# Decode states of a gated linear attention layer: worked off in four pairs between the convolution's units

**Trace summary.** The page is one execution under the profiler, slowest core; times in us unless marked ns, Lnnn a source line. Parts: engine busy times, 40 slices in busy tenths (PEclk is TensorE's granted clock), DMA queues, the critical chain, the costliest instruction groups (busy, mean ns, idle before and its releaser), DMA issues.

```text
span 953.0 us, 12598 instructions
## 1 busy us (share of the span) xinstructions
PE 820.6 (86%) x5330; PEld 662.4 (70%) x5330; DVE 295.9 (31%) x511; ACT 237.8 (25%) x347; POOL 75.6 (8%) x112
## 2 busy tenths in 40 slices
PE   4999979999889999999999989993899968878740
PEld 3899979999647999999999989992333323323210
DVE  5421242576432516111146552235000000000007
ACT  5423332454301222332231220140211211111102
POOL 3000000000131000000000000021011110010003
PEclk9999989999888999999999999995899998989975
DMA  7412211111256222222214228039899999999826
GB/s 200 130 46 87 90 44 47 42 45 45 89 158 215 60 77 89 89 88 91 88 45 168 70 104 310 1 140 408 322 403 410 409 410 409 407 409 405 327 93 234
DMA packets 86755, 173.99 MB, mean 183 GB/s; under 512 B 10946, under 2 KB 55490, under 8 KB 86132
## 3 DMA queue, kind: packets, MB, share of 16 engines
q1 hardware_dynamic: 81444, 161.51, 46.8%
q0 software_dynamic: 5264, 11.81, 3.2%
HBM read 162.77 MB, written 17.86 MB: 190 GB/s over the span
## 4 chain that ended last, share of the span: by engine, by line
PE 69%; DMA 13%; SPq 8%; DVE 4%; ACT 3%; issue 2%; POOL 1%; POOLq 0%; DVEq 0%; ACTq 0%
PE ps L1501 51%; DMA wgu<-w_up 9%; PE ps L1772 7%; SPq L381 6%; SPq L386 2%; PE ps L1789 2%; PE ps L1626 1%; PE ps L1634 1%; PE ps L1591 1%; DMA xin<-x_sample 1%; DMA xg<-moe_rows,slots 1%; PE ps L1710 1%; PE ps L1605 1%; PE ps L1603 1%; PE ps L1602 1%
## 5 line engine op out<-in xcount | busy, mean ns | idle before, releaser
L1501 PE MATMUL ps<-xh,wh 128*128 128x288 f32 x832 | 180.7, 299 | 3.8 <-ACT hist L769 2.0
L1501 PE MATMUL ps<-xh,wl 128*128 128x288 f32 x832 | 179.3, 297 | 0.0
L1501 PE MATMUL ps<-xl,wh 128*128 128x288 f32 x832 | 179.3, 298 | 0.0
L1772 PE MATMUL ps<-wgu,gx 128*64 128x512 f32 x512 | 128.9, 661 | 28.9 <-DMA wgu<-w_up 27.8
L976 DVE TENSOR_TENSOR wl<-raw,wh 128x2048 fp32r<-128x2048 f32 x36 | 82.9, 2302 | 202.0 <-ACT wh L678 201.9
L1501 PEld LDWEIGHTS ps<-xh,wh 128*128 128x128 f32 x832 | 135.2, 190 | 4.7 <-issue 2.4
L1501 PEld LDWEIGHTS ps<-xh,wl 128*128 128x128 f32 x832 | 135.3, 190 | 0.0
L1501 PEld LDWEIGHTS ps<-xl,wh 128*128 128x128 f32 x832 | 135.2, 190 | 0.0
L1772 PEld LDWEIGHTS ps<-wgu,gx 128*64 128x64 f32 x512 | 43.5, 152 | 112.8 <-issue 111.3
L678 ACT CAST wh<-raw 128x2048 fp32r<-128x2048 f32 x36 | 68.6, 1905 | 51.3 <-PE ps L1501 50.0
L1445 DVE TENSOR_TENSOR hm<-si,ps 128x256 f32<-128x256 f32 x16 | 6.7, 421 | 227.7 <-ACT si L911 227.7
(11 more groups left out here) (289 smaller groups left out, 966.1 us busy)
## 6 DMA issues: line engine op xcount, KB each, us to landing
wgu<-w_gate SPq DMA_DIRECT2D x32, 1024.0 KB, 14.5
wgu<-w_up SPq DMA_DIRECT2D x32, 1024.0 KB, 20.5
wd<-w_down SPq DMA_DIRECT2D x32, 1024.0 KB, 20.2
raw<-w_in SPq DMA_DIRECT2D x26, 1024.0 KB, 5.3
raw<-w_gla_out SPq DMA_DIRECT2D x4, 1024.0 KB, 5.0
raw<-w_o SPq DMA_DIRECT2D x4, 1024.0 KB, 5.0
y<-moe_results SPq DMA_DIRECT2D x4, 1024.0 KB, 7.9
xin<-x_prompt SPq DMA_DIRECT2D x4, 512.0 KB, 6.5
```

Source lines behind the costliest of these rows:

```text
L1501: last.append(mm(out, left(a, k), right(b, k, o), start=k == 0 and n == 0, stop=k == k_tiles - 1 and n == 2))
L1772: ins = mm(ps[half * B:(half + 1) * B, bank, :].rearrange("t (n c) -> t n c", n=2), x[:, k, half * B:(half + 1) * B], w[half][:, :, :].rea ...
```

**Starting point.**

| | before |
|---|---|
| time, median of 3 runs | 953.66 us (952.41 to 954.95) |
| the profiled execution: time, span | 954.81 us, 953.0 us |
| TensorE (PE) busy | 820.6 us, 86% of the span |
| VectorE (DVE) / ScalarE (ACT) / GpSimd (POOL) busy | 31% / 25% / 8% |
| share of the chain that ended last | TensorE 69%, DMA 13%, VectorE 4%, ScalarE 3% |
| mean granted TensorE clock | 0.928 |

**Task.**

```python
def gla(q, k, v, log_a, s0):          # per sequence; a chunk is 32 prompt tokens or the 8 new ones
    ...
    def step(S, inp):
        q_i, k_i, v_i, d_i = inp
        o = jnp.einsum('bthd,bhdv->bthv', q_i, S)
        S = S * jnp.exp(d_i)[..., None] + jnp.einsum('bthd,bthv->bhdv', k_i, v_i)
        return S, o
    ...
def mixer(...):
    cb, cc, ch, q, k, v, g, a_lr, ga, gb = jnp.split(xn @ w_in, splits, axis=-1)
    z, conv_new = short_conv(cc * ch, conv_state, w_conv)
    y_a = (cb * z) @ w_conv_out
    ...
    o, S = gla(hd(q, GLA_DK), hd(k, GLA_DK), hd(v, GLA_DV), hd(log_a, GLA_DK), gla_state)
    o = rmsnorm(o, gla_norm) * jax.nn.silu(hd(g, GLA_DV).astype(jnp.float32))
    y_b = o.astype(xn.dtype).reshape(B, L, GLA_HEADS * GLA_DV) @ w_gla_out
    m = jax.nn.sigmoid(ga) * y_a + jax.nn.sigmoid(gb) * y_b
    return m @ w_o, conv_new, S.astype(gla_state.dtype)
```

**Patch.** The eight sequences become four pairs (s, s + 4). The state matmuls go into `decode_step`, called after each of the convolution's units 2 to 9: an even step makes a pair's output and the update of two heads, an odd step the update of the other two. Each matmul writes (output) or reads (update) a tile of 32 tokens, one for each of the pair's halves, where there was one tile of 64. Two pairs of buffers are used in turn. SyncE loads pairs 0 and 1; GpSimd stores all pairs and loads pairs 2 and 3. VectorE's updates (`new_state`) are placed between its convolution operations, and the normalization of the decode output between ScalarE's. The waits for all stores move from the convolution's start to behind it.

```diff
-        s0 = [sb("s0a", [P, H, DV], at=zone_b - 4 * H * DV), sb("s0b", [P, H, DV], at=zone_z + 4 * H * DV), S]
+        sa = [sb(f"sa{i}", [P, H, DV], at=None if i else s1) for i in range(2)]
+        sb_ = [sb("sb0", [P, H, DV], at=zone_b - 4 * H * DV), S]
+        state = [sa, sb_]
...
+        def load_states(eng, d):
+            for half, s in enumerate((d, d + DB // 2)):
+                eng.dma_start(state[d % 2][half][:, :, :], st_in[s]).then_inc(st_load[d], 16)
+        def store_states(eng, d):
+            eng.wait_ge(st_ready, 2 * d + 2)
+            for half, s in enumerate((d, d + DB // 2)):
+                eng.dma_start(st_out[s], state[d % 2][half][:, :, :]).then_inc(st_store, 16)
...
 # SyncE
+            load_conv(G_CONV + 2)
+            sp.wait_ge(gla_in, NPT + 1)
+            load_states(sp, 0)
             sp.wait_ge(s_ready, NPT + 1)
             sp.dma_start(gla_prompt_new[0, 0].rearrange("h d v -> d h v"), S[:, :, :]).then_inc(out_done, 16)
-            for s in range(DB):
-                sp.wait_ge(st_ready, s + 1)
-                sp.dma_start(st_out[s], s0[s % 3][:, :, :]).then_inc(st_store, 16)
-                if s + 3 < DB:
-                    sp.wait_ge(st_store, 16 * (s + 1))
-                    sp.dma_start(s0[s % 3][:, :, :], st_in[s + 3]).then_inc(st_load[s % 3], 16)
-            for g in range(G_CONV + 2, G_GA):
-                sp.wait_ge(lo_ready, g - 1)
-                load(g % 2, win[:, :, conv[g - G_CONV]:conv[g - G_CONV] + 256])
+            load_conv(G_CONV + 3)
+            sp.wait_ge(sg_ready, 2 * NPT + 1)
+            sp.wait_ge(kv_full, NPT)
             sp.wait_ge(out_done, 16)
+            load_states(sp, 1)
+            for g in range(G_CONV + 4, G_GA):
+                load_conv(g)
...
 # GpSimd
+            for d in range(DB // 2):
+                if d >= 2:
+                    pool.wait_ge(dkv_full, 2 * d - 2)
+                pool.tensor_scalar(ksm[d % 2][0:ND, :, :], kt[0:ND, :, :], inpair[:, d:d + 1], None,
                                    ALU.mult).then_inc(km_ready, 1)
+                if d >= 1:
+                    store_states(pool, d - 1)
+                    if d + 1 < DB // 2:
+                        pool.wait_ge(st_store, 32 * d)
+                        load_states(pool, d + 1)
...
+            store_states(pool, DB // 2 - 1)
...
 # ScalarE
-            act.wait_ge(o_full, 1)
-            act.wait_ge(dkv_full, DB)
-            normed_output(NPT)
-            act.wait_ge(st_store, 16 * DB)
             for t in range(2):
...
                 high((g0 + 1) % 2, (g0 + 1) // 2 + 1)
+                if t:
+                    act.wait_ge(o_full, 1)
+                    act.wait_ge(dkv_full, DB)
+                    normed_output(NPT)
...
+            act.wait_ge(cs_full, 1)
+            copy(cso[:, :], ps[0:2 + 2 * DB, TB, :]).then_inc(cso_ready, 1)
+            act.wait_ge(st_store, 16 * DB)
...
 # VectorE
+            def new_state(step):
+                d, h0 = step // 2, step % 2 * 2
+                dve.wait_ge(dkv_full, step + 1)
+                dve.wait_ge(st_load[d], 32)
+                for half, s in enumerate((d, d + DB // 2)):
+                    st = state[d % 2][half]
+                    for hd in (h0, h0 + 1):
+                        ins = stt(st[:, hd, :], st[:, hd, :], eb[:, hd, s * DS + DS - 1:s * DS + DS],
+                                  ps[:, TB + half, (hd % 2) * DV:(hd % 2 + 1) * DV], ALU.mult, ALU.add)
...
-            dve.wait_ge(st_store, 16 * DB)
-            dve.wait_ge(o_full, 1)
             for t in range(2):
+                if t:
+                    new_state(4)
+                    new_state(5)
                 for u in range(2):
...
                         low((g0 + 1) % 2, (g0 + 1) // 2 + 1)
+                    new_state(6 * t + u)
                 for u in range(2):
...
                     tt(zl[:, ct, :], tmp[u][:, :], zh[:, ct, :].bitcast(F32), ALU.subtract).then_inc(z_ready, 1)
+                    if t == 0:
+                        new_state(2 + u)
...
 # TensorE
-            for s in range(DB):
-                pe.wait_ge(st_load[s % 3], 16 * (s // 3 + 1))
-                for hd in range(H):
-                    ins = mm(ps[0:ND, UB + hd // 2, (hd % 2) * DV:(hd % 2 + 1) * DV], qm[:, s, hd, :],
-                             s0[s % 3][:, hd, :], start=False, stop=s == DB - 1, skip_group_check=True)
...
-                pe.wait_ge(km_ready, s + 1)
-                if s:
-                    pe.wait_ge(st_ready, s)
-                for hd in range(H):
-                    ins = mm(ps[:, TB + hd // 2, (hd % 2) * DV:(hd % 2 + 1) * DV], ksm[s % 2][0:ND, hd, :],
-                             v[0:ND, NPT, hd * DV:(hd + 1) * DV], start=True, stop=True)
+            def decode_step(step):
+                d, h0 = step // 2, step % 2 * 2
+                if step % 2 == 0:
+                    pe.wait_ge(gla_in, NPT + 2)
+                    pe.wait_ge(st_load[d], 32)
+                    for hd in range(H):
+                        for half in range(2):
+                            toks = slice(half * ND // 2, (half + 1) * ND // 2)
+                            ins = mm(ps[toks, UB + hd // 2, (hd % 2) * DV:(hd % 2 + 1) * DV], qm[:, d, hd, toks],
+                                     state[d % 2][half][:, hd, :], start=False, stop=d == DB // 2 - 1,
+                                     skip_group_check=True)
+                    if d == DB // 2 - 1:
+                        ins.then_inc(o_full, 1)
+                    pe.wait_ge(km_ready, d + 1)
+                if step:
+                    pe.wait_ge(st_ready, step)
+                for hd in (h0, h0 + 1):
+                    for half in range(2):
+                        toks = slice(half * ND // 2, (half + 1) * ND // 2)
+                        ins = mm(ps[:, TB + half, (hd % 2) * DV:(hd % 2 + 1) * DV], ksm[d % 2][toks, hd, :],
+                                 v[toks, NPT, hd * DV:(hd + 1) * DV], start=True, stop=True)
                 ins.then_inc(dkv_full, 1)
...
             for g in range(G_CONV, G_GA):
                 pe.wait_ge(lo_ready, g + 1)
                 for u in range(2):
                     free(u, N_CONV // 2 + g - G_CONV)
                     feature_unit(g % 2, u, u, X).then_inc(w_used if u else unit_full, 1)
+                    unit = 2 * (g - G_CONV) + u
+                    if unit == 0:
+                        decode_scores()
+                    elif unit == 1:
+                        decode_within()
+                    elif unit < DB + 2:
+                        decode_step(unit - 2)
+            pe.wait_ge(cs_ready, 1)
+            pe.wait_ge(st_ready, DB)
```

More of the change, by code:

```diff
@@ L139, in build @@
         inseq = sb("inseq", [ND, DB])
+        inpair = sb("inpair", [ND, DB // 2])
         ss = sb("ss", [P, 32])
@@ L216, in build @@
         kiv = sb("kiv", [P, H, NKI], at=dif_at)
-        qm = sb("qm", [P, DB, H, ND], at=dif_at)
+        qm = sb("qm", [P, DB // 2, H, ND], at=dif_at)
         assert place[0] <= zone_b - 4 * H * DV
-        s0 = [sb("s0a", [P, H, DV], at=zone_b - 4 * H * DV), sb("s0b", [P, H, DV], at=zone_z + 4 * H * DV), S]
+        sa = [sb(f"sa{i}", [P, H, DV], at=None if i else s1) for i in range(2)]
+        assert place[0] <= s1 + 4 * 2 * H * DV
+        sb_ = [sb("sb0", [P, H, DV], at=zone_b - 4 * H * DV), S]
+        state = [sa, sb_]
         ksm = [bc, ec]
@@ L226, in build @@
         sgb = sb("sgb", [P, KD, T])
-        up = sb("up", [P, H, SEQ + 2])
-        assert place[0] <= zone_b
+        up = sb("up", [P, H, SEQ + 2], at=zone_a)
         ud = sb("ud", [P, H, DB, DS + 2])
         cs = sb("cs", [P, H, 2 + 2 * DB])
-        assert place[0] <= zone_b
+        assert place[0] <= s1
         h = sb("h", [P, NT, D], at=zone_v + 2 * 4 * KD * TP)
@@ L323, in build @@
         g_act, sg_ready = sem("g_act"), sem("sg_ready")
-        st_load = [sem(f"st_load{i}") for i in range(3)]
+        st_load = [sem(f"st_load{i}") for i in range(DB // 2)]
         st_store, km_ready, dkv_full, st_ready = (sem(n) for n in ("st_store", "km_ready", "dkv_full", "st_ready"))
+        pair_const = sem("pair_const")
         cc_ready, z_mul, z_hi, z_ready, cs_ready, cs_full, cso_ready = (
@@ L427, in _, with load_conv @@
                 load(g % 2, win[:, :, conv[g - G_CONV]:conv[g - G_CONV] + 256])
+            def load_conv(g):
+                sp.wait_ge(lo_ready, g - 1)
+                load(g % 2, win[:, :, conv[g - G_CONV]:conv[g - G_CONV] + 256])
+            load_conv(G_CONV + 2)
+            sp.wait_ge(gla_in, NPT + 1)
+            load_states(sp, 0)
             sp.wait_ge(s_ready, NPT + 1)
             sp.dma_start(gla_prompt_new[0, 0].rearrange("h d v -> d h v"), S[:, :, :]).then_inc(out_done, 16)
[L431 to L434, removed]
+            load_conv(G_CONV + 3)
+            sp.wait_ge(sg_ready, 2 * NPT + 1)
+            sp.wait_ge(kv_full, NPT)
             sp.wait_ge(out_done, 16)
```

(102 more changed lines are left out.)

**Outcome.** The edit saved 3.5% of the run time.

| | before | after |
|---|---|---|
| time, median | 953.03 us (952.32 to 954.95, 4 runs) | 922.6 us (922.12 to 924.24, 4 runs) |
| ratio | | 0.9653, 95% interval 0.9615 to 0.9692 |
| profiled execution: time, span | 954.81 us, 953.0 us | 922.86 us, 920.7 us |
| TensorE busy | 820.6 us, 86% | 795.8 us, 86% |
| VectorE / ScalarE / GpSimd busy | 31% / 25% / 8% | 32% / 26% / 9% |

What follows compares the result with a forecast made beforehand. TensorE's in-order work was taken as the bound: 247.5 + 76.8 units + 4 scores and within-token part + 20 states + 4 stalls = 352.3 us for the convolution's end, against 376.0; hence 930 us, range 921 to 940.

Steps and rivals of the forecast that it cites:

- forecast to gain 23.7 us: At the convolution's end: 352.3 us forecast against 376.0 before, 23.7 us earlier; whole kernel 930 us.
- TensorE's in-order work bounds this part: From the last prompt chunk's end through the convolution, everything was said to wait for TensorE's in-order work.
- the units can start at the chunk's end: The convolution was to begin at 247.5 us, the last prompt chunk's end, instead of 299.2 us.
- the waits and the clock loss go: Before the convolution, TensorE was busy 43.47 of 51.70 us at clock 0.80; the change was to remove waits and clock loss.
- nothing behind absorbs the gain: Behind the convolution, the 23.7 us by which it ends earlier were to remain in the kernel's time.
- I take 20 us for all: State matmuls of all eight states on TensorE: 20 us, against 30.6 us if nothing overlaps.
- I allow 4 us of stalls: Two buffer pairs need a store and a reload within about three units; 4 us of stalls allowed.
- halved the output: Output matmuls in paired 32-wide tiles were to halve, from 1.87 us per state at full clock.
- had no row for the update: Update matmuls, whose pairs lie in different rows: no profile row on overlap; 1.95 us per state at full clock.
- 4 us for scores and the part within the new tokens: TensorE work left besides units and states: scores, transposes and the part within new tokens, estimated about 4 us.
- the twelve units: Convolution units on TensorE: 76.8 us, taken from their gapless run at clock 1.00 before.
- The way to a slower kernel: TensorE standing 3 us at eight steps for VectorE or reload, no overlap: convolution's end 382.9, about 960 us; slower: 0.04.

**Why the prediction was right in its direction and too small in size.**

The kernel was forecast to gain 23.7 us and gained 30.4. The main cause of the gain is the place of the states' work: the convolution's units, which were ready, now run from the end of the last prompt chunk, and the states' steps lie between them, so that TensorE neither waits nor loses clock. From that chunk's end to the convolution's end it was busy for 120.3 of 128.5 us at a mean clock of 0.92 before, and is busy for 97.4 of 97.4 us at 1.00 after. With the same small tiles, buffers and GpSimd transfers, but all steps ahead of the units again, the kernel took 957.5 us, against 922.6 changed and 953 to 954 before: the small tiles without the place gained nothing that shows (some 3 us of that time are this variant's own, from work of other engines ahead of the first step).

The second part is the small tiles, which pay because the place has made TensorE's time count. With the steps between the units but no two neighbouring matmuls able to run side by side, it took 936.69 us. Of the 30.4 us, then, about 16 to 18 come with the place and the new buffers and transfers (against 953.03 us before, or 954.61 in the runs beside this one), and 14.1 with the tiles on top.

Point by point:

- That TensorE's in-order work bounds this part, that the units can start at the chunk's end, that the waits and the clock loss go and that nothing behind absorbs the gain held: the convolution ended 31 us earlier and the merge gates behind it took 102.8 us as against 103.
- The step that failed is the size of two terms of the sum, "I take 20 us for all" for the state matmuls and "I allow 4 us of stalls": 24 us together, where the trace has 15.9 and none. The state matmuls took 4 x 1.85 + 8 x 1.06 = 15.9 us. The prediction halved the output, whose pairs lie in different columns, to about 7.5 us, and had no row for the update, whose pairs lie in different rows; that left about 12.5 us for the update, which took 8.5. Both halve: without neighbours side by side they take 3.60 and 1.92 us. The Trainium skill, page TensorEngine Tiling (Array Packing), section Key Properties, states that different tiles can load weights and multiply in parallel. The trace agrees, with 1.85 against 3.60 and 1.06 against 1.92 us.
- There were no stalls because each hand-over came in time: the reload of a pair of buffers landed some 3 us before its use, and each of VectorE's updates was done before TensorE's next one, by 1.9 us where it was closest. VectorE was busy for 47.45 of 97.40 us.
- Smaller terms: 4 us for scores and the part within the new tokens were 0.44 + 0.61 + 1.87 = 2.9; the twelve units took 78.6 us instead of 76.8, since one that follows other matmuls takes 6.58 us and one that follows another unit 6.4. Sum as measured: 247.8 + 78.6 + 2.9 + 15.9 = 345.2 us, forecast 352.3. The units, underrated by 1.8 us, hid a part of what the other terms had too much.
- The way to a slower kernel, a stall of 3 us at each of eight steps with no pair overlapping, did not happen in either half. With the steps ahead of the units, though, what it feared is there: the waits for VectorE and for the store and reload of the buffers, and the lower clock, ate all that the tiles saved, and the kernel took 957.5 us.

The place alone would have been underrated by a count of idle time. Before, TensorE stood for 8.2 of the 51.7 us from the chunk's end to the first unit. The place without the tiles gave back about 17 us (128.6 us from the chunk's end to the convolution's end before, 111.2 us so); the other 9 us were busy time at a mean granted clock of 0.80. And within the stage a single wait is worth less than its length: with the steps ahead, the store and reload of the states made up 13.9 us of the chain, and taking them out of it gained 7.7 us.

**What to carry to other kernels.**

Where a chain of small steps goes back and forth between engines, look for independent matmuls that are ready and put the steps between them; price the steps as their matmuls at the full clock, and the waits between them as nothing if each hand-over ends before it is asked for. Then shorten the steps: here the 32-wide tiles gained 14 us in a full TensorE stream, and a kernel that had them in a stream that waited was no faster than the one before. When a ring of buffers is spread over the units, compare the landing of a reload with the start of the step that reads it, and the end of the vector engine's update with the matmul that overwrites what it reads; here some 3 and 1.9 us were left.

**What the runs showed of the hardware.**

- Two column tiles overlap although their matmuls are not interleaved in the program, and the trace has matmuls of the second starting ahead of earlier ones of the first: with one half's eight passes all ahead of the other's, the second half began when five of the first had started, and a pair's output took 2.74 us, between 1.85 interleaved and 3.60 without overlap. For the update's two groups of four passes the order made no difference (1.07 against 1.06 us).
- Two matmuls on different 32-row groups, writing different banks of PSUM, run side by side as well as two on different 32-column groups: eight passes of 256 columns in 1.06 instead of 1.92 us.
- A unit right behind a group of state matmuls takes about 0.2 us longer than one behind another unit (6.58 against 6.38 us), about 2 us over the convolution. The groups differ from the units in tile shape and in number format (float32 against float32r in the kernel), and no run tells the two apart.
- Short bursts ran at a low granted clock even with no transfer of states on the chain: 0.68 over 44.9 us in which TensorE was busy for 29.8, and an output of 3.39 us where it took 1.85 at 1.00.
